# A bidirectional mLSTM's heads: within each step, the query-state products are issued ahead of the exponent-value products

## The chip, the cores and the metric

One core of one Trainium2 chip runs the whole kernel. The metric is the device time of one execution in microseconds (us); three executions of the kernel before give a median of 2397.3 us (2395.5 to 2399.31).

## The reference, cut to what matters

One encoder layer is applied to two requests, of 256 and 1024 tokens (1280 tokens, ten chunks of 128), with a width of 1024. The layer projects its input, runs a windowed attention branch and a bidirectional mLSTM branch with four heads, merges them, and ends with a gated convolutional feed-forward part. The change lies in the mLSTM branch alone. For each chunk the reference computes

```
w_inter = exp(m_inter - m_t)
a   = (q k^T) * exp(d - m_t)
num = w_inter * (q C) + a v
den = w_inter * (q n) + sum(a)
h   = num / max(|den|, exp(-m_t))
C   = decay * C + (wk)^T v ;  n = decay * n + sum(wk)
```

once over the chunks forwards and once backwards. `C` (256x256) and `n` are the state that one chunk hands to the next. The numerator and denominator are thus a sum of two parts: one from the chunk itself (`a v`), one from the state that earlier chunks left (`q C`).

## The kernel before, in words

The work is laid out over five engines: TensorE (PE), VectorE (DVE), ScalarE (ACT), GpSimd (POOL) and the DMA queues. Each has its own instruction list, written out in order, and they meet at semaphores. Most matrix products are done in a split form: each fp32 operand is a high and a low part of a faster type (fp32r), and three products make one. The query-state products are not split; they are plain fp32 products of `qw` and `c_st`, and each shows in the trace as two records on PE and two weight loads.

Four heads follow each other, numbered h = 0 to 3 here. A head is two stages: `mlstm(h)`, with ten steps i = 0 to 9, and `attend(h)`, the attention. In step i the forward direction (d = 0) works on chunk i and the backward direction (d = 1) on chunk 9 - i. On PE a step is:

- `m_numden(i)`: numerator and denominator of both directions, in PSUM banks 3 and 4. First, for each direction, the exponent-value products (`values_product`, L3374 to L3376, three products of 258, 256 and 258 columns on `ex_h`, `ex_l` and `v_h`, `v_l`); then, for each direction that has a state, two query-state products (L3393, 257 columns). At the two starts of a sequence (`fresh(d, i)`: i = 0 and 2 for d = 0, i = 0 and 8 for d = 1) there is no state and no such product. The last instruction raises `m_nd`.
- `m_update(0, i)`: the forward state's update, six split products in banks 5 and 6.
- one or two groups of a dense projection (`unit_group`, L3251 to L3253, 24 products each), with the scores of a later step (`m_scores`, L3367 and L3369) in some steps.
- `m_update(1, i)`: the backward state's update, in the same banks. In steps i = 0, 3 and 9 of heads 0 to 2, and in every step of head 3, it is the last thing of its step (`a_steps`: one group), so that `m_numden(i + 1)` follows it directly. In the other steps one group or two come between.

What `m_numden(i)` waits for:

- `m_h`: VectorE has read the banks of step i - 1 (`normalise_h`);
- `m_a`: VectorE has written the exponent weights of step i (`weights`, its last instruction is L2527, `ex_low`);
- `m_q`: GpSimd has scaled the queries (`scale_queries`, L1417, `qw`);
- `m_c[0]` and `m_c[1]`: VectorE has renewed the forward and the backward state (`state`, L2548 where the state is new, L2550 elsewhere, `c_st`), which it can do only after `m_update` has filled banks 5 and 6.

VectorE's order in a step is written by hand: `normalise_h(i)`, `state(0, i)`, `weights(i + 1)`, `keys_low(0, i + 1)` (L2535), from i = 5 on `gated(i)`, then `state(1, i)`, `keys_low(1, i + 1)`. So of the four operands that `m_numden(i + 1)` takes from VectorE the backward state comes last. GpSimd's order is `scale_queries(i + 1)`, two times `scale_keys` (L1431), `mask_rows(i + 2)` (L1408, which waits for the transfer into `bw` that ScalarE issued in step i), and in some steps the split of a weight unit (L1369, L1373, L1381), which takes 3 to 6 us. `mask_rows` and the split come ahead of `scale_queries(i + 2)`.

Of the kernel before, what the change touches and what calls it, by code (L numbers as in the profile page):

```python
# [29 lines left out]
NB = T // P  # L30
NB_A = SEQ_A // P
HEADS = 4
DH = 256
# [412 lines left out]
def lin(f, h):  # L446

    if isinstance(h, int):
        return f(h)
    a, b = f(0), f(1)  # L450
    assert f(2) == 2 * b - a
    return h * (b - a) + a if b != a else a


def build(nc, w, wdn, xt, cols, bvo, sink, outs):
# [15 lines left out]
    def at(name, off, shape, dt=F32):  # L471
        return nc.alloc_sbuf_tensor_at(name, shape, dt, offset=base + off)
# [14 lines left out]
    v_h = at("v_high", 212864, [P, NB, DH + 2], F32R)  # L487
    h_acc = at("h_acc", 153664, [P, NB, DH])
    c_st = at("c_st", 163904, [P, 2, 2, DH + 1])
# [22 lines left out]
    ex_l = [at("ex_low_0", 196288, [P, 2, P], F32R), at("ex_low_1", 187488, [P, 2, P], F32R)]  # L512
    ex_h = at("ex_high", 223200, [P, 2, P], F32R)
    qw = at("qw", 197312, [P, 2, 2, P])
    wk_h = at("wk_high", 199392, [P, 2, DH], F32R)
    wk_l = at("wk_low", 224224, [P, 2, DH], F32R)
# [98 lines left out]
    ps = nc.alloc_psum_tensor("ps", [P, 8, 512], F32)  # L615

    def sem(name):
        return nc.alloc_semaphore(name)
# [42 lines left out]
    m_a = sem("m_weights")  # L661
# [94 lines left out]
    def mg_part(g, part, k):  # L756

        return mg[g][:, MG_AT[g][k], part]
# [89 lines left out]
    def seq_of(c):  # L848
        return (0, NB_A) if c < NB_A else (NB_A, NB)
# [13 lines left out]
    def chunk_of(d, i):  # L863
        return i if d == 0 else NB - 1 - i

    def fresh(d, i):

        c = chunk_of(d, i)
        lo, hi = seq_of(c)
        return c == (lo if d == 0 else hi - 1)  # L870

    def updates(d, i):

        return i + 1 < NB and not fresh(d, i + 1)

    def updates_to(d, i):

        return sum(updates(d, n) for n in range(i + 1))

    def side(d, i):  # L880

        return int(chunk_of(d, i) >= NB // 2)
# [14 lines left out]
    with ctx_block as block:  # L897
# [2339 lines left out]
        def _(pe):  # L3237
            mm = nc.tensor.matmul

            def in_unit(n):  # L3240
                return (lambda k: unit_h[:, n % SLOTS, k]), (lambda k: unit_l[:, n % SLOTS, k])

            def dense(out_ap, unit, rhs, kts=KT, k_first=0, first=True, last=True, before=None, skip=False):


                hi, lo = rhs
                for k in range(kts):
                    if before is not None:
                        before(k)
                    wh, wl = unit[0](k), unit[1](k)  # L3250
                    mm(out_ap, wh, hi(k + k_first), start=first and k == 0, stop=False, skip_group_check=skip)  # L3251
                    mm(out_ap, wh, lo(k + k_first), start=False, stop=False, skip_group_check=skip)  # L3252
                    ins = mm(out_ap, wl, hi(k + k_first), start=False, stop=last and k == kts - 1, skip_group_check=skip)  # L3253
                return ins
# [92 lines left out]
            for g in range(12, 22):  # L3347
                if g == 12 + COLS_AT:
                    pe.wait_ge(p_act, 2)
                    pe.wait_ge(s_cstp, 1)  # L3350
                    for q in range(4):
                        ins = nc.tensor.transpose(ps[:, 2, 80 * q:80 * q + 80], r80[0:80, q], ident[0:80, 0:80])
# [16 lines left out]
                        ins = mm(ps[:, 2, P * n:P * n + P], mk_t[:, dt, t], mq_t[:, dt, t], start=dt == 0, stop=dt == 1)  # L3369
                ins.then_inc(m_sc, 1)  # L3370

            def values_product(out, hi, lo, c, last):

                mm(out[:, 0:DH + 2], hi, v_h[:, c], start=True, stop=False, skip_group_check=True)  # L3374
                mm(out[:, 0:DH], hi, v_l[:, c], start=False, stop=False, skip_group_check=True)  # L3375
                return mm(out[:, 0:DH + 2], lo, v_h[:, c], start=False, stop=last, skip_group_check=True)  # L3376

            def m_numden(i, h):
                if i == 0:
                    pe.wait_ge(m_vs, NB * h + NB)  # L3380
                else:
                    pe.wait_ge(m_h, lin(lambda k: NB * k + i, h))
                pe.wait_ge(m_a, lin(lambda k: NB * k + i + 1, h))
                for d in range(2):
                    ins = values_product(ps[:, 3 + d], ex_h[:, side(d, i)], ex_l[i % 2][:, side(d, i)], chunk_of(d, i),
                                         fresh(d, i))
                if i:
                    pe.wait_ge(m_q, lin(lambda k: 9 * k + i, h))
                for d in range(2):
                    if not fresh(d, i):  # L3390
                        pe.wait_ge(m_c[d], lin(lambda k: 8 * k + updates_to(d, i - 1), h))
                        for dt in range(2):
                            ins = mm(ps[:, 3 + d, 0:DH + 1], qw[:, d, dt], c_st[:, d, dt], start=False, stop=dt == 1,  # L3393
                                     skip_group_check=True)
                ins.then_inc(m_nd, 1)

            def m_update(d, i, h):
                if not updates(d, i):
                    return
                pe.wait_ge(m_wk[d], 8 * h + updates_to(d, i))  # L3400
                if i == 0 and d == 0 and h:
                    pe.wait_ge(a_o, NB * h)
                before = updates_to(1 - d, i - 1 if d == 0 else i)
                if before:
                    pe.wait_ge(m_c[1 - d], lin(lambda k: 8 * k + before, h))
                if updates_to(d, i) > 1:
                    pe.wait_ge(m_c[d], lin(lambda k: 8 * k + updates_to(d, i) - 1, h))
                pe.wait_ge(m_wl, 16 * h + updates_to(0, i) + (updates_to(1, i) if d else updates_to(1, i - 1)))
                for dt in range(2):
                    t = slice(dt * P, (dt + 1) * P)  # L3410
                    ins = values_product(ps[:, 5 + dt], wk_h[:, d, t], wk_l[:, d, t], chunk_of(d, i), True)
                ins.then_inc(m_cu[d], 1)

            def m_turn(i, h):
# [18 lines left out]
            def mlstm(h, is_dense):  # L3433
# [3 lines left out]
                for i in range(NB):  # L3437
                    m_numden(i, h)
                    m_update(0, i, h)
                    if i > 5:  # L3440
                        m_turn(i - 1, h)
                    steps = a_steps(h)[i]
                    if i + 1 < NB // 2 and len(steps) < 2:
                        m_scores(i + 1, h)
                    unit_group("A", steps[0] // 3, steps[0] % 3, h)
                    m_update(1, i, h)
                    if i + 1 < NB // 2 and len(steps) == 2:
                        m_scores(i + 1, h)
                    for g in steps[1:]:
                        unit_group("A", g // 3, g % 3, h)  # L3450
# [152 lines left out]
            for c in range(2):  # L3603
                for k in range(KT):
# [10 lines left out]
                    for s, (a, b) in enumerate(WCH[c]):  # L3615
                        ins = dense(ps[:, pair + s, 0:b - a], in_unit(U_B + B_OUT[c] + k),
                                    (lambda kk: mg_part(c, 0, kk)[:, a:b], lambda kk: mg_part(c, 1, kk)[:, a:b]),
                                    before=before)
# [165 lines left out]
            for n in range(STEPS):  # L3784
# [13 lines left out]
                out = ps[:, bank + 2, 0:SEQ_A]  # L3798
# [3 lines left out]
                out = ps[:, bank, 0:SEQ_A]  # L3802
# [51 lines left out]
            for n in range(4):  # L3854
                c, p = n // 2, 2 + n % 2
# [118 lines left out]
```

## Time and profile before

| | before |
|---|---|
| median of three executions | 2397.3 us |
| the profiled execution, its own time | 2396.88 us |
| its span, first to last instruction | 2395.0 us |
| PE busy | 2346.5 us (98%) |
| VectorE busy | 1549.2 us (65%) |
| GpSimd busy | 1277.8 us (53%) |
| ScalarE busy | 910.4 us (38%) |
| granted clock of TensorE, mean | 0.997 of full |

The span is what the trace covers; the profiled execution's own time lies 1.9 us above it. The `mlstm` stages lie at 152 to 264 us, 441 to 554 us, 731 to 844 us and 1020 to 1107 us of the span. PE's records overlap, since matmuls are pipelined and their ends are modelled; how long PE is occupied by one is read from the distance between two starts, not from its duration. A bracket at a row's end is the time that the engine stood idle before it, and what ended that.

### The profile page before, as it was taken

Reading aid. Unit: us, or ns where it says so; the run is one execution under the profiler, and the core shown is the slowest. Engines: PE = TensorE matmul, PEld = TensorE weight load, DVE = VectorE, ACT = ScalarE, POOL = GpSimd, SP = SyncE. Lnnn points to the kernel's source line nnn. Section 1 sums busy time; section 2 is a strip of 40 time slices with the busy share of each in tenths; the row PEclk is TensorE's granted clock in tenths of the full one; section 3 lists DMA queues with packets and bytes.
Section 4 is the critical chain, followed back from the end, with each engine's and each line's share of the span. In section 5 each row is a group of like instructions: output and inputs, shape, how many; then the busy total and the mean of one; then the engine's idle time right before and its main releaser. Section 6 shows DMA issues by size and latency. Waiting matters only on the chain.

```text
span 2395.0 us, 37143 instructions
## 1 busy us (share of the span) xinstructions
PE 2346.5 (98%) x13732; PEld 2121.5 (89%) x13732; DVE 1549.2 (65%) x2700; ACT 910.4 (38%) x1858; POOL 1277.8 (53%) x1560
## 2 busy tenths in 40 slices
PE   7999999999999999999999999999999999999998
PEld 6888888888888888888888899999999999989886
DVE  6734467454674547755786643999787787965447
ACT  5212443224442244324544112554433334542443
POOL 3365522555225641346452548797555555966576
PEclk9999999999999999999999999999999999999999
DMA  3132210321112311223454443332444434487873
GB/s 138 50 104 93 67 40 27 108 90 54 36 40 98 101 51 31 68 79 123 129 163 161 139 152 119 125 114 89 157 141 146 151 132 146 143 279 246 285 237 119
DMA packets 186956, 285.66 MB, mean 119 GB/s; under 512 B 14344, under 2 KB 126824, under 8 KB 186776
## 3 DMA queue, kind: packets, MB, share of 16 engines
q1 hardware_dynamic: 139320, 241.99, 30.4%
q10 hardware_dynamic: 47456, 41.31, 5.8%
q8 instruction: 109, 1.79, 0.3%
q14 instruction: 71, 0.58, 0.1%
HBM read 203.48 MB, written 79.68 MB: 118 GB/s over the span
## 4 chain that ended last, share of the span: by engine, by line
PE 85%; DVE 7%; DVEq 2%; DMA 2%; POOL 2%; ACT 1%; issue 1%; SPq 0%; ACTq 0%; POOLq 0%
PE ps L3251 18%; PE ps L3253 18%; PE ps L3252 18%; PE ps L3760 3%; PE ps L3761 3%; PE ps L3762 3%; PE ps L3297 3%; PE ps L3299 3%; PE ps L3298 3%; PE ps L3485 2%; PE ps L3393 2%; PE ps L3505 2%; PE ps L3374 1%; PE ps L3376 1%; PE ps L3375 1%
## 5 line engine op out<-in xcount | busy, mean ns | idle before, releaser
L3251 PE MATMUL ps<-ht_h,unit_h 128*128 128x512 f32 (+1 forms) x1408 | 503.9, 358 | 0.3 <-issue 0.3
L3253 PE MATMUL ps<-ht_h,unit_l 128*128 128x512 f32 (+1 forms) x1408 | 498.4, 354 | 0.0
L3252 PE MATMUL ps<-ht_l,unit_h 128*128 128x512 f32 (+1 forms) x1408 | 498.1, 354 | 0.0
L1369 POOL TENSOR_TENSOR unit_h<-unit_raw,colt 128x256 fp32r<-128x256 f32 x320 | 207.0, 677 | 275.6 <-DMA unit_raw<-w 275.3
L3253 PEld LDWEIGHTS ps<-ht_h,unit_l 128*128 128x128 f32 x1408 | 265.9, 189 | 37.3
L3251 PEld LDWEIGHTS ps<-ht_h,unit_h 128*128 128x128 f32 x1408 | 266.2, 189 | 36.0 <-issue 0.7
L3252 PEld LDWEIGHTS ps<-ht_l,unit_h 128*128 128x128 f32 x1408 | 266.2, 189 | 35.3 <-issue 0.5
L1373 POOL TENSOR_TENSOR unit_l<-unit_raw,unit_h 128x256 fp32r<-128x256 f32 x320 | 247.3, 804 | 11.4
L3251 PE MATMUL ps<-operands,unit_h 128*128 128x320 f32 (+1 forms) x740 | 230.5, 312 | 1.5 <-POOL sum_l L1542 1.0
L3253 PE MATMUL ps<-operands,unit_l 128*128 128x320 f32 (+1 forms) x740 | 229.4, 310 | 0.0
L3252 PE MATMUL ps<-operands,unit_h 128*128 128x320 f32 (+1 forms) x740 | 229.3, 310 | 0.0
L1542 POOL TENSOR_TENSOR unit_l<-unit_raw,unit_h 128x256 fp32r<-128x256 f32 x164 | 157.8, 987 | 94.2 <-DVE unit_raw L2918 94.2
L1542 POOL TENSOR_TENSOR sum_l<-sum_raw,sum_h 128x256 fp32r<-128x256 f32 x132 | 137.6, 1062 | 91.8 <-DVE sum_raw L2925 77.0
L1463 POOL TENSOR_TENSOR v_high<-v_raw,colt 128x256 fp32r<-128x256 f32 x40 | 27.1, 677 | 237.1 <-DVE o_st L2433 237.1
L3251 PE MATMUL ps<-operands,sum_h 128*128 128x320 f32 (+1 forms) x456 | 142.0, 311 | 1.6 <-POOL sum_l L1542 1.6
L3251 PEld LDWEIGHTS ps<-operands,unit_h 128*128 128x128 f32 x740 | 139.4, 188 | 3.8 <-POOL unit_l L1542 2.5
L3253 PE MATMUL ps<-operands,sum_l 128*128 128x320 f32 (+1 forms) x456 | 141.2, 310 | 0.0
L3252 PE MATMUL ps<-operands,sum_h 128*128 128x320 f32 (+1 forms) x456 | 140.9, 309 | 0.0
L3252 PEld LDWEIGHTS ps<-operands,unit_h 128*128 128x128 f32 x740 | 139.4, 188 | 0.1
L3253 PEld LDWEIGHTS ps<-operands,unit_l 128*128 128x128 f32 x740 | 139.3, 188 | 0.0
L2253 ACT ACTIVATE prob<-prob,small 128x384 f32<-128x384 f32 (+1 forms) x160 | 90.0, 565 | 117.1 <-DVE small L2635 117.1
L1582 POOL TENSOR_TENSOR block_l<-block_raw,block_h 128x256 fp32r<-128x256 f32 x120 | 105.8, 918 | 49.5 <-ACT block_h L1895 49.5
(388 smaller groups left out, 6046.8 us busy)
## 6 DMA issues: line engine op xcount, KB each, us to landing
unit_raw<-w SPq DMA_DIRECT2D x149, 512.0 KB, 3.9
bw<-exponent_rows_scratch ACTq DMA_DIRECT2D x40, 256.0 KB, 3.6
down_raw<-wdn SPq DMA_DIRECT2D x24, 384.0 KB, 4.0
side_raw<-side_sum_scratch SPq DMA_DIRECT2D x24, 384.0 KB, 6.1
block_raw<-weight_sum_scratch SPq DMA_DIRECT2D x16, 576.0 KB, 4.3
gate_scratch<-g_st SPq DMA_DIRECT2D x28, 256.0 KB, 3.4
stage<-f_scratch SPq DMA_DIRECT2D x28, 256.0 KB, 3.1
side_sum_scratch<-stage SPq DMA_DIRECT2D x14, 512.0 KB, 2.8
```

The lines of the kernel that those rows point to most:

```text
L1369: nc.gpsimd.tensor_tensor(unit_h[:, slot, k:k + 2], unit_raw[:, slot, k:k + 2], one_col.unsqueeze(2).to_broadcast([P, 2, P]), ALU.mult)
L1373: last = nc.gpsimd.tensor_tensor(unit_l[:, slot, k:k + 2], unit_raw[:, slot, k:k + 2], unit_h[:, slot, k:k + 2].bitcast(F32), ALU.subtract)
L1542: last = nc.gpsimd.tensor_tensor(lo[:, k:k + 2], raw[:, k:k + 2], hi[:, k:k + 2].bitcast(F32), ALU.subtract)
L1582: last = nc.gpsimd.tensor_tensor(blk_l[n][:, a:b], blk_raw[n][:, a:b], blk_h[n][:, a:b].bitcast(F32), ALU.subtract)
L2253: nc.scalar.activation(prob[:, r, a:b], prob[:, r, a:b], ACT.Exp, bias=small[:, 20 + r:21 + r], scale=HD ** -0.5, accum_out=small[:, 24 + ...
L3251: mm(out_ap, wh, hi(k + k_first), start=first and k == 0, stop=False, skip_group_check=skip)
L3252: mm(out_ap, wh, lo(k + k_first), start=False, stop=False, skip_group_check=skip)
L3253: ins = mm(out_ap, wl, hi(k + k_first), start=False, stop=last and k == kts - 1, skip_group_check=skip)
L3297: mm(ps[:, bank, :], ht_h[:, k, t], unit_h[:, 0:4, k], start=k == 0, stop=False)
L3298: mm(ps[:, bank, :], ht_h[:, k, t], unit_l[:, 0:4, k], start=False, stop=False)
L3299: ins = mm(ps[:, bank, :], ht_l[:, k, t], unit_h[:, 0:4, k], start=False, stop=k == KT - 1)
L3760: mm(out, wh, hi, start=first, stop=False, skip_group_check=True)
```

## The change

In `m_numden` the query-state products of both directions are issued first and open the accumulation (the first of each direction has `start=True`), and the exponent-value products follow them and close it. The wait for `m_a` moves with the exponent-value products behind the query-state products; the waits for `m_q` and `m_c[d]` come ahead of it. Where a direction is fresh, its exponent-value products open the accumulation as they did. `values_product` gets a parameter `first` for that; `m_update` passes `True` and is the same as before. `m_nd` is raised by the last exponent-value product in every step.

```diff
-            def values_product(out, hi, lo, c, last):
+            def values_product(out, hi, lo, c, first, last):
 
-                mm(out[:, 0:DH + 2], hi, v_h[:, c], start=True, stop=False, skip_group_check=True)
+                mm(out[:, 0:DH + 2], hi, v_h[:, c], start=first, stop=False, skip_group_check=True)
...
                     pe.wait_ge(m_h, lin(lambda k: NB * k + i, h))
-                pe.wait_ge(m_a, lin(lambda k: NB * k + i + 1, h))
-                for d in range(2):
-                    ins = values_product(ps[:, 3 + d], ex_h[:, side(d, i)], ex_l[i % 2][:, side(d, i)], chunk_of(d, i),
-                                         fresh(d, i))
                 if i:
                     pe.wait_ge(m_q, lin(lambda k: 9 * k + i, h))
                 for d in range(2):
                     if not fresh(d, i):
                         pe.wait_ge(m_c[d], lin(lambda k: 8 * k + updates_to(d, i - 1), h))
                         for dt in range(2):
-                            ins = mm(ps[:, 3 + d, 0:DH + 1], qw[:, d, dt], c_st[:, d, dt], start=False, stop=dt == 1,
-                                     skip_group_check=True)
+                            mm(ps[:, 3 + d, 0:DH + 1], qw[:, d, dt], c_st[:, d, dt], start=dt == 0, stop=False,
+                               skip_group_check=True)
+                pe.wait_ge(m_a, lin(lambda k: NB * k + i + 1, h))
+                for d in range(2):
+                    ins = values_product(ps[:, 3 + d], ex_h[:, side(d, i)], ex_l[i % 2][:, side(d, i)], chunk_of(d, i),
+                                         fresh(d, i), True)
                 ins.then_inc(m_nd, 1)
```

## Rows read from the trace of the kernel before

**Rows 1.** The page: busy time, and the chain that ended last by engine.
```profile
PE 2346.5 (98%) x13732; PEld 2121.5 (89%) x13732; DVE 1549.2 (65%) x2700; ACT 910.4 (38%) x1858; POOL 1277.8 (53%) x1560
...
PE 85%; DVE 7%; DVEq 2%; DMA 2%; POOL 2%; ACT 1%; issue 1%; SPq 0%; ACTq 0%; POOLq 0%
```

**Rows 2.** PE's waits, 140 to 1110 us: us in total, times, longest.
```profile
PE ps L3374 <- DVE ex_low L2527: 2.0, 5, 0.8
...
PE ps L3393 <- DVE c_st L2550: 1.4, 3, 1.0
```

**Rows 3.** A group of instructions, 140 to 1110 us: busy, mean ns | idle before.
```profile
L2550 DVE SCALAR_TENSOR_TENSOR c_st<-c_st,decay,ps 128x514 f32<-128x514 f32 x48 | 35.7, 743 | 14.5 <-PE ps L3376 14.5
```

**Rows 4.** Timeline, head 0 step 1: start us, length us, engine, line, operation.
```profile
161.24 0.28 PE L3374 MATMUL ps<-v_high,ex_high 128*128 128x258 f32 x1
...
161.44 0.69 DVE L2548 COPY c_st<-ps 128x514 f32<-128x514 f32 x1 [4.03 <-PE ps L3376]
...
161.94 1.90 PE L3393 MATMUL ps<-c_st,qw 128*128 128x257 f32 x8
...
163.49 0.47 PE L3251 MATMUL ps<-ht_h,unit_h 128*128 128x256 f32 x1
163.80 0.28 PE L3252 MATMUL ps<-ht_l,unit_h 128*128 128x256 f32 x1
```

**Rows 5.** Timeline, head 0 step 3, from the end of the group ahead of it.
```profile
186.24 0.68 DVE L2527 TENSOR_TENSOR ex_low<-ex,ex_high 128x256 fp32r<-128x256 f32 x1
...
186.64 0.28 PE L3253 MATMUL ps<-ht_h,unit_l 128*128 128x256 f32 x1
...
187.07 0.36 PE L3374 MATMUL ps<-v_high,ex_high 128*128 128x258 f32 x1 [0.15 <-DVE ex_low L2527]
187.27 0.28 PE L3375 MATMUL ps<-v_low,ex_high 128*128 128x256 f32 x1
...
187.72 0.74 DVE L2550 SCALAR_TENSOR_TENSOR c_st<-c_st,decay,ps 128x514 f32<-128x514 f32 x1
...
189.43 0.47 PE L3374 MATMUL ps<-v_high,wk_high 128*128 128x258 f32 x1
```

**Rows 6.** Timeline, head 0 steps 4 and 5, PE, VectorE and GpSimd.
```profile
197.86 0.29 PE L3374 MATMUL ps<-v_high,ex_high 128*128 128x258 f32 x1
...
198.06 0.75 DVE L2550 SCALAR_TENSOR_TENSOR c_st<-c_st,decay,ps 128x514 f32<-128x514 f32 x1 [3.22 <-PE ps L3376]
...
201.46 0.74 POOL L1408 TENSOR_TENSOR bw<-bw,mask 128x256 f32<-128x256 f32 x1 [2.68 <-DMA bw<-exponent_rows_scratch]
...
210.09 0.28 PE L3374 MATMUL ps<-v_high,ex_high 128*128 128x258 f32 x1
...
210.57 0.74 DVE L2550 SCALAR_TENSOR_TENSOR c_st<-c_st,decay,ps 128x514 f32<-128x514 f32 x1
```

**Rows 7.** Timeline, head 3 step 2, where the backward direction alone has a state.
```profile
1036.34 0.32 PE L3374 MATMUL ps<-v_high,ex_high 128*128 128x258 f32 x1
...
1036.54 0.75 DVE L2550 SCALAR_TENSOR_TENSOR c_st<-c_st,decay,ps 128x514 f32<-128x514 f32 x1
...
1037.43 1.11 PE L3393 MATMUL ps<-c_st,qw 128*128 128x257 f32 x4 [0.18 <-DVE c_st L2550]
```

**Rows 8.** Timeline, head 3 steps 7 and 8, to the turn of step 8.
```profile
1085.57 0.43 ACTq L2107 DMA_DIRECT2D bw<-exponent_rows_scratch  x1
...
1087.30 0.75 DVE L2550 SCALAR_TENSOR_TENSOR c_st<-c_st,decay,ps 128x514 f32<-128x514 f32 x1
...
1088.10 1.14 PE L3393 MATMUL ps<-c_st,qw 128*128 128x257 f32 x4 [0.28 <-DVE c_st L2550]
...
1091.78 0.80 DVE L2524 TENSOR_TENSOR ex_high<-ex,s_sv 128x256 fp32r<-128x256 f32 x1 [0.25 <-ACT ex L2158]
...
1093.97 0.36 PE L3374 MATMUL ps<-v_high,ex_high 128*128 128x258 f32 x1 [0.72 <-DVE ex_low L2527]
...
1097.57 0.66 PE L3421 MATMUL ps<-ident,h_acc 128*128 128x128 f32 x4 [1.06 <-ACT h_acc L2228]
```

More of the change, by code:

```diff
@@ L3410, in m_update @@
                     t = slice(dt * P, (dt + 1) * P)
-                    ins = values_product(ps[:, 5 + dt], wk_h[:, d, t], wk_l[:, d, t], chunk_of(d, i), True)
+                    ins = values_product(ps[:, 5 + dt], wk_h[:, d, t], wk_l[:, d, t], chunk_of(d, i), True, True)
                 ins.then_inc(m_cu[d], 1)
```

## The prediction, made before the changed kernel was run

> **What bounds the kernel now.** I read the busy times and the chain of waits on the page first. PE is busy for 98% of the span and holds 85% of the chain that ended last [rows 1]. What lengthens PE's own list, or makes PE stand idle inside it, is therefore paid nearly in full, unless PE would have waited for something else a little later anyway. The change touches only the four `mlstm` stages, so I then listed PE's waits between 140 and 1110 us. Only two kinds belong to `m_numden`'s operands and are worth over a microsecond: five waits for the exponent weights, 2.0 us together, and three for the state, 1.4 us together with one of 1.0 us [rows 2]. Last I read the timeline of each of the 40 steps, and noted for each when PE was ready for `m_numden` (I call that moment R: the start that its first product would have had with no wait), and when VectorE's and GpSimd's last writes ended relative to R.
>
> **Sizes.** The six exponent-value products of a step hold PE from 161.24 to 161.94 us, 0.70 us, or about 0.12 us each [rows 4]; other steps give up to 0.72, and I take 0.71. The query-state products of both directions start at 161.94, and the product two after them starts at 163.80; that one would start 0.12 after its predecessor, so they hold PE for 163.80 - 0.12 - 161.94 = 1.74 us, 0.87 us a direction [rows 4]. (The start at 163.49 is early by 0.19 us: the next product is let in while the last fp32 one still runs. I add these 0.19 us where I read the end of the query-state products from the next start.)
>
> **What the change removes and adds on PE: nothing.** The same 36 steps have query-state products, with the same counts and columns. The change of type from fp32r to fp32 and back happens once a step before and after. Whether a product opens, continues or closes the accumulation costs nothing that the rows show: the opening L3374 and the products after it stand at the same 0.12 us. For an fp32 product of 257 columns that opens an accumulation there is no row; I take 0, since the split products show no difference, with 0.02 us either way for each of 64 as the bound, which would be 1.3 us and has no reason behind it in the trace.
>
> **What it moves: the cover of the backward state.** Before, `m_c[1]` was needed at R + 0.71 + 0.87 = R + 1.58 us, behind the exponent-value products and the forward direction's query-state products. Now it is needed at R + 0.87, or at R where the forward direction is fresh. What is queued behind the waiting instruction on PE is the whole rest of the step. VectorE renews the backward state last in its step, in 0.74 us (L2550) or 0.69 us (L2548) [rows 3, 4]. A wait that PE meets costs more than the operand's lateness. From the end of the VectorE write to PE's start I read 0.05 us in head 3 step 7 (1088.05 to 1088.10) [rows 8] and 0.14 us in head 3 step 2 (1037.29 to 1037.43) [rows 7]; and the first product after a wait is followed by the next after 0.20 instead of 0.12 us [rows 5], 0.08 more. So a late state costs its lateness plus 0.13 to 0.22 us. In nearly all cases the wait stands between the two directions' products as in rows 8, so I take 0.15.
>
> That restart can be weighed against the Trainium skill, page TensorE: Matmul & The Clock Gate, section Single matmul latency: it gives a lone warm product (398 + N)/2.4 ns and a back-to-back one N/2.4 + 2.5 ns, for 257 columns 273 and 110 ns. By this estimate a restart would expose 0.16 us rather than 0.08, and some dozen restarts would add about 1 us to the sum. The row of this kernel shows 0.08, and I keep it.
>
> **The steps, one by one.** `m_q` and `m_c[0]` come before R everywhere but in head 3 step 5, so the first query-state products can start at R.
>
> - Step 1 of all heads. `m_update(1, 0)` ends just before R. The copy of the state ends at 162.13, R + 0.89 [rows 4]. Now due at R + 0.87: 0.89 + 0.15 - 0.87 = 0.17 us lost, where 0.69 us of slack was before. Four times: 0.68.
> - Step 2. Heads 0 to 2: the state is ready 0.2 to 0.3 us before R, nothing. Head 3: the forward direction is fresh, PE already waits for the state behind the exponent-value products, and resumes at 1037.43 [rows 7]. The products that filled that time now come after it: 0.71 lost.
> - Step 3, heads 0 to 2. R is 186.64 + 0.12 = 186.76. The weights are 0.16 late, so before the step ended at 189.43 + 0.19 = R + 2.86. The state ends at 188.46, R + 1.70 [rows 5]. Now the backward products start at R + 1.85 and the step ends at 1.85 + 0.87 + 0.71 = R + 3.43. The wait for the weights is gone, a larger one for the state has come: 0.57 lost each, 1.71 for three. Head 3: `m_update(1, 2)` comes directly before, as in step 4 [rows 6], with the state at the same R + 0.95, 0.23 lost.
> - Steps 4 and 5, heads 0 to 2. Step 4: R is 197.86, state at 198.81, R + 0.95, 0.23 late with the 0.15 [rows 6]. Step 5: R is 210.09, state at 211.31, R + 1.22 [rows 6], which alone would lose 0.50 (heads 1 and 2: 0.42 and 0.58). But this state hangs on GpSimd's keys, and GpSimd came to them from `mask_rows` at 201.46, released by a transfer that was issued before step 4's `m_numden` [rows 6], and then worked without a pause. That chain does not move with step 4's loss. So step 4's loss is given back in step 5, and both together lose 0.50: 1.50 for three heads.
> - Steps 4 and 5, head 3. The same chain: PE waits for the state in step 5 before as well (the longest wait, 1.0 us [rows 2]), and the full 0.71 is lost, with step 4's 0.23 inside it.
> - Steps 6 to 9, heads 0 to 2: the state is ready two or more us before R, or is not used: nothing.
> - Steps 6 to 8, head 3. Step 6's 0.24 (state at R + 0.96) is again absorbed by step 7, where the state ends at 1088.05 and PE waited for it before as well [rows 8]: 0.71 lost in all. Step 8 has a forward state only, and the weights are late (PE starts at 1093.97, 0.88 after R): there the change hides the whole wait and PE gains 0.88. But PE next waits at 1097.57 for the turned values [rows 8], which hang on VectorE's weights of step 8. They start at 1091.78 after 0.25 us of idle time, released by ScalarE [rows 8]; with `m_nd` of step 7 late by 0.71, VectorE's work before them uses up these 0.25 and moves them by 0.46. So steps 6 to 8 end 0.46 later, not 0.17 earlier.
> - Step 9, head 3: as step 1, 0.17.
>
> Heads 0 to 2: 3 x (0.17 + 0.57 + 0.50) = 3.72. Head 3: 0.17 + 0.71 + 0.23 + 0.71 + 0.46 + 0.17 = 2.45. Sum 6.2 us. Outside PE nothing is dearer: VectorE, ScalarE and GpSimd are released by `m_nd` as before, later by what PE lost. The profiled execution's 2396.88 becomes 2403.1; it lies 0.4 us below the median of 2397.3, so the predicted median is **2403.5 us**.
>
> **Ends of that sum.** Upward: 0.22 instead of 0.15 for some twelve new waits gives 0.8, and if nothing is given back by the GpSimd chain (four times 0.23 and 0.24) another 1.2: +8.2. Downward: 0.13 instead of 0.15 takes 0.2, step 8's gain kept takes 0.6, step 1's loss regained in step 3 takes 0.5: +4.9. The executions before spread 1.9 us to either side. That gives 2400.3 to 2407.4, and I give 2400 to 2408.
>
> **The rivals.**
>
> - *Given back.* PE's loss is regained because later waits are set by chains that PE does not hold back, or VectorE's write comes in time after all. Time 2397.3, at most 2401. For it: head 3's steps show such chains. Against it: the waits in the attention stages hang on PE's own products a few us earlier, and move along. 13%.
> - *Faster: the query-state products fill the wait for the weights.* Five waits of 2.0 us together [rows 2] would vanish, with 5 x 0.08 of restarts: 2397.3 - 2.4 = 2394.9. It decides wherever the backward state is ready by R + 0.72 or is not needed. Step 8 of head 3 is such a place. In the three steps 3, the state comes after the weights on VectorE's list, 1.54 us later (186.92 to 188.46) [rows 5], which is more than the 0.87 that the forward products give. 4%.
> - *Much slower: the cover is lost whole.* If in each of the 20 steps with a state after R (1, 3, 4, 5 in heads 0 to 2; 1 to 7 and 9 in head 3) the full 0.71 is lost, because PE cannot run the forward products up to the wait at full pace, or VectorE slips behind by each step's loss: 20 x 0.71 = 14.2, 2411.5. It needs a state at R + 1.43 or later with the 0.15; I read that in five of these steps only. 8%.
> - My forecast, 75%. Its lower part reaches below the bound.
>
> A difference of 0.2% (4.8 us, up to 2402.1) is about what a measurement of this kernel tells from none. Faster by over 0.2%: the faster rival's 2.4 us lie within the bound, and only the spread of the executions and the unknown cost of opening products could carry them past it, 2%. Within: the other 2% of that rival, 13% of the first and 12% of my own case, 27%. Slower: 71%.
>
> **What would show it.** In the changed profile the wait of PE for `ex_low` at L3374 should vanish, and PE's waits for `c_st` at L3393 should grow from 3 (1.4 us) to around 20, with 5 to 9 us in all, some 0.1 us in each step 1, about 1 us in step 3. The two should stand between the directions' products (four records, then a gap, then four). PE's busy time should be the same. The `mlstm` stages of heads 0 to 2 should each be 1.2 us longer, that of head 3 2.5 us, and the attention stages unchanged. The forecast is wrong if PE's waits for `c_st` stay below 0.1 us in steps 1 and 4, if steps 3 end no later than R + 2.9, or if a pair of query-state products takes other than 1.74 us when it opens the accumulation.

## The result, and the profile after

| | before | after |
|---|---|---|
| median of the executions | 2396.81 us (6) | 2405.49 us (6) |
| ratio, after to before | | 1.0040 (95% interval 1.0028 to 1.0051) |
| profiled execution, its own time | 2396.88 us | 2405.77 us |
| its span | 2395.0 us | 2403.9 us |

The change makes the kernel 8.7 us slower. I had forecast 6.2 us, and 2403.5 us with a range of 2400 to 2408. The direction, the range and the mechanism of the lost cover held. One term, steps 4 and 5 of head 3, was too small by 1.6 to 1.9 us, because I had not counted a fall of TensorE's clock.

The page of the kernel after (busy time, and the chain that ended last by engine; rows 1 answer to it):

```profile
PE 2349.9 (98%) x13732; PEld 2120.3 (88%) x13732; DVE 1541.4 (64%) x2700; ACT 909.0 (38%) x1858; POOL 1278.1 (53%) x1560
...
PE 82%; DVE 8%; DVEq 3%; DMA 2%; POOL 2%; ACT 2%; issue 1%; SPq 0%; POOLq 0%; ACTq 0%
```

PE ran the same 13732 products. Its share of the chain fell from 85% to 82% [rows 1], VectorE's rose. PE's waits between 140 and 1120 us in the kernel after (us in total, times, longest; rows 2 answer to it):

```profile
PE ps L3389 <- DVE c_st L2550: 5.6, 7, 1.3
PE ps L3505 <- DVE prob L2647: 2.6, 7, 0.4
PE ps L3421 <- ACT h_acc L2228: 1.9, 1, 1.9
PE ps L3389 <- issue: 1.9, 1, 1.9
```

The query-state products are L3389 here. Their waits for the state grew from 1.4 us [rows 2] to 5.6 us, and the wait for `ex_low` is gone. I had looked for around 20 waits for the state and the view has 7: it counts only idle time that PE's pipelined records leave visible, and the small waits of steps 1 and 4 stand in it as longer records. Step 1 of head 0 shows one (timeline of the kernel after; rows 4 answer to it):

```profile
161.07 2.08 PE L3389 MATMUL ps<-c_st,qw 128*128 128x257 f32 x8
161.27 0.69 DVE L2548 COPY c_st<-ps 128x514 f32<-128x514 f32 x1 [4.03 <-PE ps L3376]
...
162.81 0.47 PE L3374 MATMUL ps<-v_high,ex_high 128*128 128x258 f32 x1
163.12 0.28 PE L3375 MATMUL ps<-v_low,ex_high 128*128 128x256 f32 x1
```

From the first query-state product to the second one behind them are now 163.12 - 161.07 = 2.05 us, where rows 4 have 163.80 - 161.94 = 1.86. The 0.19 us more are the wait for the backward state: its copy ends at 161.96, and the fifth of the eight records starts 0.95 us after the first instead of 0.87. By its start alone the wait is 0.08 us, just under the 0.1 us that I had set as a sign of being wrong; the other 0.11 us stand in the spacing behind it.

Step 3 of head 0 in the kernel after (rows 5 answer to it):

```profile
186.88 1.03 PE L3389 MATMUL ps<-c_st,qw 128*128 128x257 f32 x4
...
187.83 0.74 DVE L2550 SCALAR_TENSOR_TENSOR c_st<-c_st,decay,ps 128x514 f32<-128x514 f32 x1
...
188.62 1.14 PE L3389 MATMUL ps<-c_st,qw 128*128 128x257 f32 x4 [0.71 <-DVE c_st L2550]
189.41 0.47 PE L3374 MATMUL ps<-v_high,ex_high 128*128 128x258 f32 x1
...
190.31 0.28 PE L3374 MATMUL ps<-v_high,wk_high 128*128 128x258 f32 x1
```

The forward products start at R = 186.88 with no wait for the weights. Then PE stands idle until the state lands at 188.57. The step ends at 190.31, R + 3.43, as forecast to the hundredth; before it ended at R + 2.86 [rows 5].

### The profile page after: what moved, and what is told of

It is laid out like the page before. It is cut to its first block, busy times and chain, and to the rows that moved or that the text cites. A ratio compares the mean times of both kernels' runs of the same rounds, so it can differ in the third digit from the quotient of the medians.

```text
span 2403.9 us, 37107 instructions
## 1 busy us (share of the span) xinstructions
PE 2349.9 (98%) x13732; PEld 2120.3 (88%) x13732; DVE 1541.4 (64%) x2700; ACT 909.0 (38%) x1858; POOL 1278.1 (53%) x1560
## 4 chain that ended last, share of the span: by engine, by line
PE 82%; DVE 8%; DVEq 3%; DMA 2%; POOL 2%; ACT 2%; issue 1%; SPq 0%; POOLq 0%; ACTq 0%
PE ps L3251 17%; PE ps L3253 17%; PE ps L3252 17%; PE ps L3297 3%; PE ps L3299 3%; PE ps L3298 3%; PE ps L3760 3%; PE ps L3761 3%; PE ps L3762 3%; PE ps L3485 2%; PE ps L3389 2%; PE ps L3505 2%; PE ps L3519 1%; PE ps L3518 1%; PE ps L3376 1%
```

## Where the forecast's terms stood

I read the same moments from the trace of the kernel after, and from a second profile of it (`a1_after_again` below). Numbers are us lost in the step against the kernel before:

| steps | forecast | first profile | second |
|---|---|---|---|
| 1, each head | 0.17 | 0.20 to 0.21 | 0.20 to 0.21 |
| 2, heads 0, 1, 2 | 0 | 0.08, 0.55, 0.02 | 0 |
| 2, head 3 | 0.71 | 1.11 | 0.71 |
| 3, heads 0 to 2 | 0.57 | 0.57 to 0.59 | 0.57 to 0.58 |
| 3, head 3 | 0.23 | 0.23 | 0.23 |
| 4 and 5, heads 0, 1, 2 | 0.50 | 0.46, 0.55, 0.55 | 0.51, 0.33, 0.58 |
| 4 and 5, head 3 | 0.71 | 2.33 | 2.62 |
| 6 to 8 and the turn, head 3 | 0.46 | 0.73 | 0.35 |
| 9, head 3 | 0.17 | 0.19 | 0.28 |
| shift at the end of head 3 | 6.2 | 9.3 | 7.7 |

The second column of measurements adds up to 8.1 and not to 7.7: 0.4 us were won outside the steps, between heads 1 and 2. By stage, heads 0 to 2 are 1.3, 1.9 and 1.4 us longer in the first profile and 1.3, 1.1 and 1.3 in the second, where I had forecast 1.2 each, and head 3 is 4.8 and 4.4 us longer instead of 2.5. What lies behind head 3 is not compared by single profiles: each of them has a stretch of half clock at 2130 to 2160 us that the change does not touch, 6.8 us long in the kernel before and 3.4 in the kernel after.

All terms but one repeat or scatter around the forecast. The scatter in step 2 is not free of the change, though. A transfer into `bw` landed later there in some executions, and the state with it: in head 1 of the kernel after, GpSimd's `mask_rows` behind the transfer starts 0.65 us later against R than in the kernel before. In the old order the backward state is due at R + 0.71 in this step, in the new order at R. In step 2 of head 1 in the kernel after, and of head 2 in `b4_free` (below), where step 2 keeps the old order (R is 464.54 and 752.33 us):

```profile
464.15 0.73 DVE L2550 SCALAR_TENSOR_TENSOR c_st<-c_st,decay,ps 128x514 f32<-128x514 f32 x1
...
465.03 1.11 PE L3389 MATMUL ps<-c_st,qw 128*128 128x257 f32 x4 [0.33 <-DVE c_st L2550]
```

```profile
752.09 0.74 DVE L2550 SCALAR_TENSOR_TENSOR c_st<-c_st,decay,ps 128x514 f32<-128x514 f32 x1
...
753.05 1.03 PE L3393 MATMUL ps<-c_st,qw 128*128 128x257 f32 x4
```

The state lands at R + 0.34 and costs 0.55 us in the new order; it lands at R + 0.50 and costs nothing in the old one. In the profiles of all runs, heads 0 to 2 lose 0.1 us each in step 2 on average where they have the new order (24 heads: nothing in most, up to 0.78 us), and at most 0.06 where the backward state keeps its old place (15 heads).

The term that is wrong in both profiles is head 3, steps 4 and 5. Its step 5 in the kernel after, then the granted clock in three stretches around it (columns: stretch, its length, busy us and count of PE, of the weight loads, VectorE, ScalarE and GpSimd, TensorE's clock, DMA share, GB/s):

```profile
1072.27 1.11 PE L3389 MATMUL ps<-c_st,qw 128*128 128x257 f32 x4 [1.86 <-issue]
...
1073.52 0.74 DVE L2550 SCALAR_TENSOR_TENSOR c_st<-c_st,decay,ps 128x514 f32<-128x514 f32 x1
...
1074.31 2.08 PE L3389 MATMUL ps<-c_st,qw 128*128 128x257 f32 x4 [0.93 <-DVE c_st L2550]
1075.83 0.78 PE L3374 MATMUL ps<-v_high,ex_high 128*128 128x258 f32 x1
1076.40 0.41 PE L3375 MATMUL ps<-v_low,ex_high 128*128 128x256 f32 x1
```

```profile
1070.00:1074.40 4.40, 1.61 (x9) 0.97 (x7) 2.46 (x5) 0.40 (x2) 4.18 (x6) 0.98 0.37 119
1074.40:1077.80 3.40, 3.40 (x12) 3.03 (x13) 0.34 (x2) 0.51 (x2) 0.04 (x1) 0.52 0.00 0
1077.80:1082.00 4.20, 4.20 (x23) 3.53 (x22) 3.80 (x12) 0.00 (x0) 1.98 (x3) 1.00 0.00 0
```

PE finds neither the scaled queries nor the state, and stands idle twice, 1.86 and 0.93 us, with one pair of products between. Then the granted clock is 0.52 for 3.4 us, that is the lower of its two levels, 1.2 GHz. The second pair of query-state products takes 1.52 us to the next start instead of 0.79, and the six exponent-value products take 1.64 us (1075.83 to 1077.47) instead of 0.90. In the kernel before, the exponent-value products stood between the waits (0.81, 0.24 and 0.95 us), and the clock stayed at 1.00:

```profile
1065.08 0.36 PE L3374 MATMUL ps<-v_high,ex_high 128*128 128x258 f32 x1 [0.81 <-DVE ex_low L2527]
...
1066.27 1.14 PE L3393 MATMUL ps<-c_st,qw 128*128 128x257 f32 x4 [0.24 <-POOL qw L1417]
...
1068.36 1.14 PE L3393 MATMUL ps<-c_st,qw 128*128 128x257 f32 x4 [0.95 <-DVE c_st L2550]
```

## The experiments

Each is compared with the kernel before on the same chip. Line numbers shift a little with each edit; in a2 to b4 the query-state products are L3393 again. Where the edits below say `queries(d)`, `values(d)`, `queries_ready()` and `weights_ready()`, they are the products and waits of `m_numden` under names, with the opening and closing flags set by the order.

**a1_after_again.** The changed kernel, unedited.

> The changed kernel itself, unedited, for a second profile and a tighter ratio. Cover theory (the backward state is due 0.71 us earlier and its write is the last to land): PE waits for c_st again in steps 1, 3, 4, 5, and 8.7 us more than before. If the clock drop of head 3 step 5 belongs to the change, TensorE's clock is granted at half again there, for some 3.4 us; if it was chance, this profile shows it elsewhere or not at all and the kernel is about 1.6 us faster than in the first profile.

Measured: 2404.58 against 2396.05 us, +8.5 (ratio 1.0038, 1.0025 to 1.0050). The granted clock falls at the same place:

```profile
1072.80:1076.20 3.40, 2.91 (x9) 2.54 (x10) 0.83 (x2) 0.69 (x2) 0.36 (x1) 0.50 0.00 0
```

So the half clock in step 5 of head 3 belongs to the change. The 0.55 us of head 1 step 2 are gone: the late state there was that execution's, and what the change did was to make such lateness cost time.

**a2_heads012_new** and **a3_head3_new.** One part of the change each.

```diff
+if h < HEADS - 1:        # a3: h == HEADS - 1
+    the new order
+else:
+    the old order
```

> New order in heads 0 to 2, old order in head 3. Cover theory: each of the three heads loses 0.2 (step 1) + 0.57 (step 3) + 0.5 (steps 4 and 5), with some tenths for transfers that land late in step 2: +4.2 us in all (3.7 to 4.6), and full clock in head 3. Rival (every reordered step pays the same, since the fp32 products open the accumulation: 8.7 us over 36 steps): 27 of 36 steps, +6.5 us.

> New order in head 3 alone. Cover theory with the clock drop: +4.5 us (2.5 to 3 for the waits, 1.6 for half clock in step 5). Cover theory without a clock drop: +2.5 to 3. Rival (equal price per reordered step): 9 of 36 steps, +2.2 us.

Measured: a2 2400.42 against 2396.05, +4.4 (1.0018, 1.0009 to 1.0026). a3 2400.47, +4.4 (1.0018, 1.0009 to 1.0027). The two halves add up to the whole. Nine reordered steps of head 3 cost as much as 27 of the other heads, so an equal price for each reordered step would have to be off by a factor of three; a3's lower bound, 1.0009, is the 2.2 us of that rival, and a2's upper bound lies at 6.2 us below its 6.5. In a3's head 3 the clock falls again at step 5 (pauses of 1.98 and 0.93 us), in a2's it does not.

**b3_swap.** The suspected cost enlarged: the backward direction's query-state products come first.

```diff
-for d in range(2):
+for d in (1, 0):
     queries(d)
```

> As the changed kernel, but the backward direction's query-state products come ahead of the forward direction's. The backward state is then due at R instead of R + 0.87. Cover theory: 0.87 us more in each of steps 1, 3, and once in 4 and 5 of heads 0 to 2 (7.8), and in steps 1, 3, 5, 7, 9 of head 3 (4.4): 12.2 us slower than the changed kernel, +21 against before, more if the clock drops further. Rival (equal price per reordered step, not the state's lateness): as the changed kernel, +8.7.

Measured: 2418.01 against 2396.25, +21.8 (1.0088, 1.0073 to 1.0103). The waits between 140 and 1130 us, and step 1 of head 0:

```profile
PE ps L3393 <- DVE c_st L2550: 15.8, 12, 3.3
PE ps L3393 <- DVE c_st L2548: 4.4, 5, 0.9
```

```profile
162.24 1.98 PE L3393 MATMUL ps<-c_st,qw 128*128 128x257 f32 x8 [0.88 <-DVE c_st L2548]
```

What the order on PE costs goes by how soon after R the backward state is due: due at R + 1.58, nothing; at R + 0.87, 8.7 us; at R, 21.8 us, forecast 21. In this run too the clock falls in step 5 of head 3, behind a single pause of 3.3 us. The rival of an equal price per step is out.

**c1_state_early.** The late operand made early, in heads 0 to 2 alone (head 3 keeps the old order on PE).

```diff
 normalise_h(i, h)
 state(0, i, h)
+if i in (2, 4):           # heads 0 to 2
+    state(1, i, h)
 weights(i + 1, h)
 keys_low(0, i + 1, h)
 ...
-state(1, i, h)
+if not i in (2, 4):
+    state(1, i, h)
```

> New order in heads 0 to 2 (as a2), and there VectorE renews the backward state ahead of the next step's weights after steps 2 and 4, where the state's update is done a group earlier. In steps 3 and 5 the state then lands before R, and the weights land 0.74 us later than in a2, about R + 0.9 in step 3, inside the 1.74 us of the query-state products. Cover theory: step 3 ends at R + 2.45 instead of R + 3.43, step 5 loses nothing: 3.8 us faster than a2, +0.6 against before. Rival (equal price per reordered step, or any cost of the order on PE itself): as a2, +4.4.

Measured: 2397.42 against 2396.63, +0.8 (1.0004, 0.9995 to 1.0012), where the same order on PE without the edit on VectorE gave +4.4 (a2). Step 3 of head 0, where the query-state products are L3397 and the exponent-value products L3378 to L3380:

```profile
186.24 0.68 DVE L2527 TENSOR_TENSOR ex_low<-ex,ex_high 128x256 fp32r<-128x256 f32 x1
...
186.75 1.90 PE L3397 MATMUL ps<-c_st,qw 128*128 128x257 f32 x8
...
188.30 0.47 PE L3378 MATMUL ps<-v_high,ex_high 128*128 128x258 f32 x1
...
189.20 0.29 PE L3378 MATMUL ps<-v_high,wk_high 128*128 128x258 f32 x1
```

All eight records run through, and the step ends at R + 2.45. It is 0.40 us shorter than in the kernel before, as the new order was fit to be: here it hides the wait for the weights. Step 5 loses nothing. Steps 1 and 4 still lose 0.21 and 0.24 us, and the gain in step 3 nearly pays for them. My expectation had one detail wrong: the weights of step 3 did not move by 0.74 us (they end at R + 0.17, before at R + 0.16), because the state's update now falls into time in which VectorE waited for the scores.

**b4_free.** The new order only where no state is late: steps 6 to 9 of heads 0 to 2, and step 8 of head 3.

> New order only where the table of steps finds no late state: steps 6 to 9 of heads 0 to 2 and step 8 of head 3 (13 steps); old order elsewhere. Cover theory: 0 (-0.3 to +0.3); step 8 of head 3 gains 0.9 us and PE waits as much longer for the turned values behind it. Rival (equal price per reordered step, 0.24 us): +3.1 us.

Measured: 2396.59 against 2396.25, +0.3 (1.0002, 0.9993 to 1.0011). Reordering as such costs nothing; the rival's 3.1 us lie outside. In its profiled execution (span 2397.6 us) step 8 of head 3 gained 0.71 us, and the wait for the turned values behind it grew, from 1.06 us [rows 8] to 2.00. Behind this wait the clock fell:

```profile
1097.38 1.10 PE L3444 MATMUL ps<-ident,h_acc 128*128 128x128 f32 x4 [2.00 <-ACT h_acc L2228]
```

```profile
1097.30:1100.80 3.50, 3.42 (x10) 2.89 (x11) 3.36 (x5) 1.56 (x5) 3.50 (x6) 0.52 0.37 110
```

PE was 1.2 us ahead of the kernel before at the end of step 8 and 1.3 us behind at the start of step 9. A gain ahead of a wait that hangs on another chain did not only vanish there, it became a loss. That is this execution, at 2399.36 us the second slowest of eleven; the median shows no loss.

**b1_fill.** The clock put to the test: idle products in the first pause of head 3 step 5, nowhere else.

```diff
+if (h, i) == (HEADS - 1, 5):
+    for n in range(14):
+        mm(ps[:, 3, 0:DH + 2], v_h[:, 0, 0:P], v_h[:, 0], start=True, stop=True, skip_group_check=True)
 queries_ready()
```

> The changed kernel with 14 idle products (v_h by v_h into bank 3, overwritten by the opening product) ahead of the wait for the scaled queries, in head 3 step 5 alone: 1.7 us of extra work in a wait of 2 us. Clock theory (the long pause there takes TensorE to half clock): the second pair of query-state products and the six exponent-value products behind it run at full clock again, and the kernel is 1.6 us faster than the changed one, +7.1 against before. Rival (the slow stretch has another cause, such as the late state itself): no gain, +8.7 or a little more.

Measured: 2402.51 against 2396.25, +6.3 (1.0026, 1.0017 to 1.0035). Step 5 of head 3, the fill being L3406, and the clock of the stretch behind it:

```profile
1069.09 1.84 PE L3406 MATMUL ps<-v_high 128*128 128x258 f32 x14
...
1071.25 1.14 PE L3393 MATMUL ps<-c_st,qw 128*128 128x257 f32 x4 [0.32 <-POOL qw L1417]
...
1073.33 1.14 PE L3393 MATMUL ps<-c_st,qw 128*128 128x257 f32 x4 [0.95 <-DVE c_st L2550]
1074.12 0.47 PE L3374 MATMUL ps<-v_high,ex_high 128*128 128x258 f32 x1
1074.42 0.28 PE L3375 MATMUL ps<-v_low,ex_high 128*128 128x256 f32 x1
```

```profile
1074.50:1078.00 3.50, 3.50 (x22) 3.10 (x21) 2.56 (x8) 0.00 (x0) 2.02 (x3) 1.00 0.00 0
```

The second pause is the same 0.95 us, the state as late as ever; only the first pause is filled. The clock stays at 1.00, the second pair takes 0.79 us to the next start and the six products 0.90. Steps 4 and 5 of head 3 lose 0.95 us (0.24 and 0.71) where they lost 2.33 and 2.62. The whole kernel is 2.2 us faster than a1 by the differences to before; the intervals (+4.1 to +8.4 here, +6.0 to +12.0 there) overlap, so the total alone would not decide it, but the clock and the records of this stretch do. They are of one execution, and the mean granted clocks of the others agree: 0.997 to 0.998 in the ten executions of b1, 0.995 to 0.997 in the eleven of the changed kernel (the first six and a1's five). One such stretch of 3.4 us lowers the mean by 0.0007, by my estimate from its length.

**b2_not35.** The old order in head 3 step 5 alone, the new one elsewhere.

> The changed kernel with the old order in head 3 step 5 alone. Clock theory: the cover of 0.71 us is back (0.48 net, as step 4's loss is inside it) and so is the full clock (1.6): 2.1 us faster than the changed kernel, +6.6 against before. Without a clock effect 0.5 us faster, +8.2.

Measured: 2402.71 against 2396.25, +6.5 (1.0024, 1.0015 to 1.0033), with full clock in step 5. It fits the clock's share; 8.2 lies just outside the interval's end of 7.9.

**a4_hybrid.** One direction of the change: forward query-state products first, backward ones last.

```diff
 queries_ready()
 queries(0)
 weights_ready()
 values(0)
 values(1)
 queries(1)
```

> The forward direction's query-state products open, then both directions' exponent-value products, then the backward direction's query-state products. The backward state is due at R + 1.58 again, as in the kernel before. Cover theory: all losses gone, and the wait for the weights in steps 3 is filled by the forward products, 0.14 us each, so -0.4 us against before (-1 to +0.3). The wait for the scaled queries in head 3 step 5 comes first but the state still ends it. Rival (opening with fp32 products costs by itself): half of the 64 pairs open, +4 us.

Measured: 2397.70 against 2396.05, +1.6, not told from no change (1.0006, 0.9997 to 1.0015). In its profile the losses are gone and each step 3 of heads 0 to 2 is 0.12 to 0.14 us shorter, as expected; head 3 ends 0.9 us earlier than in the kernel before. That the median shows none of it stays open. In this profile the clock stays at 1.00 in head 3, though PE pauses for 2.12 us ahead of step 5 and for 1.78 us at the turned values; in b4, c2 and c3 a pause at the turned values came with half clock, and it may have in other executions of a4.

**c2_pool_before**, **c3_pool_hybrid** and **c4_pool_after.** GpSimd's chain in head 3 shortened, with three orders on PE.

```diff
+if h == HEADS - 1 and i in LAST_TAKE:
+    take_rest(a_unit(h, LAST_TAKE.index(i) + 2), LAST_TAKE.index(i) + 1)
 if i + 2 < NB:
     mask_rows(i + 2, h)
-if h == HEADS - 1 and i in LAST_TAKE:
-    take_rest(a_unit(h, LAST_TAKE.index(i) + 2), LAST_TAKE.index(i) + 1)
```

> The kernel before, with GpSimd's split of a weight unit in head 3 put ahead of mask_rows, into the time in which GpSimd waits for the transfer. The scaled queries of step 5 then land 2.2 us earlier, the weights about 0.9 us later. If GpSimd's chain is what holds the state of head 3 step 5, that step ends 0.8 us earlier: -0.8 against before (-1.5 to 0). Rival (the weights become the bound in steps 5 and 7, and what is gained on the queries is lost there): 0 to +1.

> The same GpSimd edit with the order of a4 (forward query-state products, exponent-value products, backward query-state products). In head 3 step 5 the forward products fill the wait for the weights: the step ends at about R + 4.1 instead of R + 5.2. With a4's 0.4 in steps 3: -1.5 against before (-2.5 to 0). Rival: step 8's gain makes a longer pause at the turned values and the clock falls there, as in b4, +1.7: 0.

> The changed kernel with the same GpSimd edit. In head 3 step 5 the scaled queries are there at R, so the pause of 2 us at the step's start is gone, and the state lands about 1.1 us earlier: one pause of some 2.3 us instead of two of 2 and 1. If full clock is kept, the step ends at about R + 4.8 instead of R + 7.2: 2.4 us faster than the changed kernel, +6.2 against before. If the clock falls all the same: 0.8 us faster, +7.8.

Measured: c2 2397.30 against 2396.63, +0.7 (1.0004, 0.9995 to 1.0013). c3 2396.99, +0.4 (1.0000, 0.9991 to 1.0009). c4 2404.37, +7.7 (1.0030, 1.0019 to 1.0042). The edit did in step 5 what it was made for: in c2 the step is 1.29 us shorter than before, in c3 1.90 us, and in c4 1.28 us shorter than in the kernel before where it had been 2.1 us longer, at full clock. In c2 and c3 nothing of it reached the end, and the forecasts of -0.8 and -1.5 us did not come; c3's rival, 0, did. c4's +7.7 is the forecast for a clock that falls, while its profile, which is of the fastest of six executions (2402.20 us), has full clock all through head 3. The mean granted clock was 0.998 in that execution and down to 0.996 in the others, so some of them may have had the fall; no profile shows it. PE's waits in c2, and the first one in c3 (there L3436):

```profile
PE ps L3374 <- DVE ex_low L2527: 3.0, 4, 1.4
...
PE ps L3421 <- ACT h_acc L2228: 2.1, 1, 2.1
```

```profile
PE ps L3436 <- ACT h_acc L2228: 3.1, 1, 3.1
```

The wait for the turned values before step 9 takes it all back: 1.06 us before [rows 8], 2.1 in c2, 3.1 in c3, and in both the clock falls behind it. In c3 PE is 3.2 us ahead at the end of step 8 and 0.4 us behind at the start of step 9. Part of this is the edit's own doing. The turned values hang on VectorE's two passes over `h_acc` (L2584) in step 8. In the kernel before, GpSimd is idle beside them; in c2 the moved split of the weight unit runs there, and they take over twice as long. First the kernel before, then c2:

```profile
1095.16 0.43 DVE L2584 SCALAR_TENSOR_TENSOR o_ld_odd<-h_acc 128x256 f32<-128x256 f32 x1
```

```profile
1093.54 3.33 POOL L1381 TENSOR_TENSOR unit_l<-unit_raw,unit_h 128x256 fp32r<-128x256 f32 x4 [2.09 <-ACT unit_h L2020]
1093.56 0.99 DVE L2584 SCALAR_TENSOR_TENSOR o_ld_odd<-h_acc 128x256 f32<-128x256 f32 x1
...
1094.48 0.94 DVE L2584 SCALAR_TENSOR_TENSOR o_ld_odd<-h_acc 128x256 f32<-128x256 f32 x1
```

The two passes last 0.77 us from first start to last end in the kernel before and 1.86 us in c2. The 1.09 us between them are what the wait grew by in c2 (from 1.06 to 2.14). Between steps 8 and 9 PE lost 2.63 us there in all; the other 1.55 us fall into the stretch of half clock. An edit that puts the split elsewhere was not run. In c4 the wait is 3.07 us long, and the clock stays at 1.00:

```profile
1103.23 0.66 PE L3421 MATMUL ps<-ident,h_acc 128*128 128x128 f32 x4 [3.07 <-ACT h_acc L2228]
```

No version here beats the kernel before.

## Why the prediction was right, and where it was not

- **What bounds, and that the change moves no work.** Right. Same products, same 1.74 us for eight query-state records where nothing is late; b4 shows that the order is free by itself.
- **The cover of the backward state.** Right, and shown from three sides: due date moved (before, after, b3: 0, 8.7, 21.8 us), the operand moved (c1 against a2: 0.8 and 4.4 us), and parts (a2 and a3). The rival "cover lost whole" (14.2 us) fell with steps 1 and 4, which lose 0.20 and 0.24 us and not 0.71: the forward products do cover 0.87 us.
- **The price of a wait**, 0.15 us beyond the lateness. In step 1 it is 0.06 from the end of the copy to the product and 0.11 in the spacing behind it, 0.17 in all. The estimate from the Trainium skill, TensorE: Matmul & The Clock Gate, section Single matmul latency, had 0.16 us for the restart alone where the trace has 0.08 to 0.11. (That section gives the lone product, for bf16; the figure for a product in a stream stands in the section behind it, Back-to-back issue gap.)
- **Given back by GpSimd's chain.** Right in steps 4 and 5 of heads 0 to 2: in a1 head 0 loses 0.24 in step 4, and the state of step 5 lands at R + 0.97 where it was R + 1.22. Wrong in step 5 of head 3, where I had put step 4's 0.23 inside the 0.71: in b1, at full clock, step 4 loses 0.24 and step 5 the full 0.71 on top, 0.95 in all.
- **Steps 4 and 5 of head 3: the term that failed.** I counted 0.71 us for the lost cover and took PE's clock for granted. The six exponent-value products were not only cover; they kept PE at work between two waits. With them moved, two pauses with four records between them stood where three of at most 0.95 us had stood, and PE ran at 1.2 GHz for 3.4 us behind them. Term measured: 2.33 and 2.62 us. b1 takes the half clock away with nothing but idle work, and b2 with the old order in this step. The records in the half-clock stretch account for 0.73 + 0.74, and the first product behind it for a little more: 1.5 to 1.6 us.
- **Step 8's gain.** It came (0.94 and 0.95 us) and was taken back at the turned values, 0.87 and 0.72 us, as the forecast had it.
- **The rival "faster"** fell at the steps 3, by VectorE's order; c1 shows that it would have come true there (0.40 us a step) had the state been early.
- **The sum.** 6.2, the 1.6 of the clock, the 0.24 of head 3's step 4, 0.1 in the four steps 1 and 0.3 in step 2 of heads 0 to 2 make 8.4, against 8.7 and 8.5 measured. The intervals reach 2 to 4 us to either side, so the fit of the totals is no proof; the records of the single steps carry it. That 2405.49 us lay in the range is owed in part to a range made wide for other reasons: none of its bounds held a fall of the clock.

## What to carry to other kernels

Before reordering the operands' uses of an accumulation, list for each step when each operand lands relative to the moment at which the engine is ready, and put the one that lands last to the end: a product that waits for nothing yet is cover for the one that does, and the cover lost is its length less the slack, not its length. Slack that looks idle in one profile may be what hides a late transfer in another execution. Ask also what stands between two waits: work that keeps TensorE busy there may be keeping its clock. Where one engine's work is moved, look at what then runs beside it: VectorE's pass L2584 took 0.42 us with GpSimd idle and 0.68 to 0.95 us with GpSimd busy throughout, in the kernel before alone. And a gain ahead of a wait that another chain sets is worth nothing, or less than nothing if the longer pause costs the clock.

## What the runs showed of the hardware that I had not expected

TensorE's granted clock fell to the lower level, 1.2 GHz, behind pauses far shorter than those that I would have looked for: in step 5 of head 3 after 1.86 and 0.93 us of idle time with one 1.1 us group between (kernel after; 2.32 and 0.93 in a1, 1.98 and 0.93 in a3), and after single pauses of 2.00 us (b4), 2.1 us (c2) and 3.1 us (c3) ahead of small transposes. It stayed at 1.00 after 0.32 and 0.95 us with a fill between (b1), and in step 5 of the kernel before. But it also stayed at 1.00 after 1.95 us ahead of the transposes in the kernel after, after 2.12 and 0.21 us in step 5 of a4, and after 3.07 us ahead of the transposes in c4, the same pause as in c3. So the length of a pause alone does not say whether the clock falls, and what decides between c3 and c4 stays open. The low stretch was 3.4 us long each time, and what it cost was what ran in it: 1.5 to 1.6 us. The Trainium skill, TensorE: Matmul & The Clock Gate, Part 1, says that the gate follows how busy the array has lately been; by that rule filling a pause with idle products keeps the clock, and b1's profile agrees.
